# Projecting q, rq and rg in plain fp32 from the raw weights, with a fifth raw slot

**Profile.** One profiled execution on the slowest core, in us unless ns is written; L12 is line 12 of the kernel. 1 busy time (PEld: TensorE's weight loads), 2 busy tenths in 40 slices (PEclk: granted clock), 3 DMA queues, 4 the chain that ended last, 5 costly groups with the idle time before them and its releaser, 6 DMA issues.

```text
span 328.2 us, 4276 instructions; the slowest of 8 cores (320.0 to 328.2 us)
## 1 busy us (share of the span) xinstructions
PE 274.6 (84%) x1330; PEld 214.7 (65%) x1330; DVE 230.3 (70%) x258; ACT 180.6 (55%) x274; POOL 4.2 (1%) x9
## 2 busy tenths in 40 slices
PE   0266999998798699679999739898999997997995
PEld 0024767688586478457678538677888875785883
DVE  0645235287789875897779737865898867969993
ACT  1425145474839209809761035929778647857870
POOL 1020000100000000000000000000000000000000
PEclk9999999999799889999999969787999999999999
DMA  4999999980499856099299999994799999999601
GB/s 71 318 296 289 289 301 303 294 290 21 140 304 293 283 141 245 5 276 330 97 215 286 253 223 348 307 350 163 258 280 302 353 305 334 317 328 330 261 9 64
DMA packets 33581, 81.01 MB, mean 247 GB/s; under 512 B 1872, under 2 KB 11288, under 8 KB 32536
## 3 DMA queue, kind: packets, MB, share of 16 engines
q1 hardware_dynamic: 33216, 80.03, 77.9%
q0 software_dynamic: 240, 0.68, 1.2%
q10 hardware_dynamic: 104, 0.03, 0.1%
HBM read 80.22 MB, written 0.52 MB: 246 GB/s over the span
## 4 chain that ended last, share of the span: by engine, by line
PE 33%; DMA 25%; DVE 16%; ACT 13%; issue 8%; SPq 3%; DVEq 0%; ACTq 0%
DMA raw<-in_w_mlp 11%; DMA raw<-in_w_ada 10%; PE ps L457 10%; PE ps L459 9%; PE ps L461 9%; ACT ht_f L897 4%; DMA raw<-in_w_out 4%; DVE lo L1129 3%; ACT hi L856 3%; DVE acc L1212 2%; PE ps L543 2%; DVE acc L1200 2%; DVE stg L1162 1%; DVE rinv L1160 1%; SPq L385 1%
## 5 line engine op out<-in xcount | busy, mean ns | idle before, releaser
L1129 DVE TENSOR_TENSOR lo<-raw,hi 128x1024 fp32r<-128x1024 f32 x86 | 101.5, 1220 | 22.1 <-ACT hi L856 22.1
L856 ACT ACTIVATE hi<-raw 128x1024 fp32r<-128x1024 f32 x86 | 85.9, 1054 | 35.2 <-DMA raw<-in_w_out 16.7
L457 PE MATMUL ps<-wkv_hi,ht_hi 128*128 128x512 f32 x128 | 43.2, 420 | 1.9 <-DVE ht_lo L1173 1.8
L459 PE MATMUL ps<-wkv_lo,ht_hi 128*128 128x512 f32 x128 | 40.6, 399 | 0.0
L461 PE MATMUL ps<-wkv_hi,ht_lo 128*128 128x512 f32 x128 | 40.0, 394 | 0.0
L457 PEld LDWEIGHTS ps<-wkv_hi,ht_hi 128*128 128x128 f32 x128 | 23.0, 195 | 9.7 <-issue 6.3
L459 PEld LDWEIGHTS ps<-wkv_lo,ht_hi 128*128 128x128 f32 x128 | 24.8, 193 | 5.6
L461 PEld LDWEIGHTS ps<-wkv_hi,ht_lo 128*128 128x128 f32 x128 | 24.5, 192 | 5.5
L457 PE MATMUL ps<-hi,h_hi 128*128 128x512 f32 x64 | 25.6, 401 | 1.2 <-DVE lo L1129 0.7
L461 PE MATMUL ps<-hi,h_lo 128*128 128x512 f32 x64 | 25.0, 391 | 0.0
L459 PE MATMUL ps<-lo,h_hi 128*128 128x512 f32 x64 | 24.9, 390 | 0.0
(11 more groups left out here) (183 smaller groups left out, 416.1 us busy)
## 6 DMA issues: line engine op xcount, KB each, us to landing
raw<-in_w_mlp SPq DMA_DIRECT2D x32, 1024.0 KB, 17.6
raw<-in_w_ada SPq DMA_DIRECT2D x32, 512.0 KB, 9.8
raw<-in_w_ada SPq DMA_DIRECT2D x8, 1024.0 KB, 11.7
raw<-in_w_in SPq DMA_DIRECT2D x7, 1024.0 KB, 12.5
wkv_f<-in_w_in SPq DMA_DIRECT2D x8, 512.0 KB, 13.2
stg<-x_later SPq DMA_DIRECT2D x5, 512.0 KB, 9.2
raw<-in_w_out SPq DMA_DIRECT2D x4, 512.0 KB, 11.6
raw<-in_w_out SPq DMA_DIRECT2D x2, 1024.0 KB, 13.6
```

Of the source, the lines that this page charges most:

```text
L457: pe.matmul(b, thi, w, start=first, stop=False)
L459: pe.matmul(b, thi, w, start=False, stop=False)
L856: act.activation(hi_half(n), raw_half(n), ACT.Copy).then_inc(s_whi, 1)
L1129: dve.tensor_tensor(lo_half(n), raw_half(n), hi_half(n).bitcast(F32), ALU.subtract).then_inc(s_wlo, 1)
```

**Timings so far.**

| what | value |
|---|---|
| median of three runs | 329.35 us |
| profiled execution, time | 329.82 us |
| its span (slowest core) | 328.2 us |
| TensorE / VectorE / ScalarE busy | 274.6 / 230.3 / 180.6 us |
| DMA moved | 81.01 MB, mean 247 GB/s |
| VectorE low parts of weights (L1129), 86 | 101.5 us, 1220 ns each |
| ScalarE high parts of weights (L856), 86 | 85.9 us, 1054 ns each |

**Computes.**

```python
h = rms_norm(x, norm1_g) * (1.0 + scale1) + shift1      # scale, shift, gate: c_act @ w_ada + b_ada
aq, ak, av, rq, rk, rv, rg = jnp.split(h @ w_in, offsets, axis=-1)
attn = sliding_window_sink_attention(aq, ak, av, q_norm_g, k_norm_g, sinks)
ret = multiscale_retention(rq, rk, rv, rg, ret_norm_g)  # state over all earlier chunks
x = x + gate1 * (jnp.concatenate([attn, ret], axis=-1) @ w_out)
h = rms_norm(x, norm2_g) * (1.0 + scale2) + shift2
x = x + gate2 * (jnp.square(jax.nn.relu(h @ w_mlp1)) @ w_mlp2)
```

**Patch.** The projections of q, rq and rg are each eight plain fp32 matmuls of 512 columns, which read the landed weights and an fp32 copy of the own block (`own_f`), in place of 24 fp32r passes on split parts. Their twelve high and twelve low parts are no longer made. ScalarE makes the fp32 copy in eight steps in the first stage. Of the three rooms for high parts that exist from the start, one now holds `own_f` and the other two together are a fifth raw slot, used by units ahead of ("mod2", 5); all three are rooms for high parts again from w_out on.

```diff
--- before.py
+++ after.py
@@ -67,7 +67,15 @@
 N_HALVES = 2 * len(WEIGHTS)
 RAW_EARLY, RAW_LATE = 4, 4
 HI_EARLY, HI_FIRST, HI_LATE = 3, 2, 5
-FIRST_GATE = 10
+EXTRA = RAW_EARLY + RAW_LATE
+OWN_HALVES = range(2, FIRST_OUT)
+N_SPLIT = N_HALVES - len(OWN_HALVES)
+
+
+def split_no(n):
+
+    assert n not in OWN_HALVES
+    return n if n < OWN_HALVES[0] else n - len(OWN_HALVES)
 
 
 def ring_slots(users, spans):
@@ -82,8 +90,11 @@
     return slots, before
 
 
-RAW_SLOT, RAW_BEFORE = ring_slots(len(STREAM), [(0, len(STREAM))] * RAW_EARLY + [(STREAM.index(("up", 0)), len(STREAM))] * RAW_LATE)
-HI_SLOT, HI_BEFORE = ring_slots(N_HALVES, [(0, N_HALVES)] * HI_EARLY + [(0, FIRST_GATE)] * HI_FIRST + [(FIRST_OUT + 3, N_HALVES)] * HI_LATE)
+RAW_SLOT, RAW_BEFORE = ring_slots(len(STREAM), [(0, len(STREAM))] * RAW_EARLY + [(STREAM.index(("up", 0)), len(STREAM))] * RAW_LATE
+                                  + [(0, STREAM.index(("mod2", 5)))])
+EXTRA_LAST = STREAM[max(_n for _n, _slot in enumerate(RAW_SLOT) if _slot == EXTRA)]
+HI_SLOT, HI_BEFORE = ring_slots(N_SPLIT, [(split_no(FIRST_OUT), N_SPLIT)] * HI_EARLY + [(0, split_no(FIRST_OUT))] * HI_FIRST
+                                + [(split_no(FIRST_OUT + 3), N_SPLIT)] * HI_LATE)
 UNIT = {u: n for n, u in enumerate(STREAM)}
 
 
@@ -231,7 +242,8 @@
         RAWS = [room(8) for _ in range(RAW_EARLY)]
         HIS = [room(4) for _ in range(HI_EARLY)]
 
-        RAWS += [WKV + 8 * KB * i for i in range(RAW_LATE)]
+        own_f = at("own_f", [KT, P], HIS[0])
+        RAWS += [WKV + 8 * KB * i for i in range(RAW_LATE)] + [HIS[1]]
         HIS += [MIXA, PRT] + [WKV + 32 * KB + 4 * KB * i for i in range(HI_LATE)]
         HID = WKV + 52 * KB
         hid = at("hid", [2, HALF], HID)
@@ -275,7 +287,7 @@
         s_cid, s_vrow, s_misc, s_own = sem("c_and_identity_loaded"), sem("vectors_loaded"), sem("misc_loaded"), sem("own_loaded")
         s_xf = [sem(f"first_blocks_loaded_{j}") for j in range(X_PARTS)]
         s_x = [sem("block_loaded_even"), sem("block_loaded_odd")]
-        s_raw = [sem(f"raw_loaded_{i}") for i in range(RAW_EARLY + RAW_LATE)]
+        s_raw = [sem(f"raw_loaded_{i}") for i in range(EXTRA + 1)]
         s_wkv = [sem(f"wkv_loaded_{k}") for k in range(KT)]
         s_brow, s_gain = sem("gate_bias_loaded"), sem("gain_loaded")
         s_out = sem("out_stored")
@@ -328,7 +340,19 @@
             return lo_slot[RAW_SLOT[UNIT[unit_of(n)]]][:, n % 2, :]
 
         def hi_half(n):
-            return hi_slot[HI_SLOT[n]][:, :]
+            return hi_slot[HI_SLOT[split_no(n)]][:, :]
+
+        def wait_read(eng, u):
+
+            user, j = u
+            if user == "mod1":
+                eng.wait_ge(s_unit, j + 1)
+            elif user == "mod2":
+                eng.wait_ge(s_acc0, j + 1)
+            elif user == "gate":
+                eng.wait_ge(s_acc1, j + 1)
+            else:
+                eng.wait_ge(s_used, 2 * WEIGHTS.index(u) + 2)
 
         def wait_raw(eng, u):
 
@@ -365,16 +389,8 @@
                 name, i = u
                 before = RAW_BEFORE[n]
                 if before is not None:
-                    user, j = STREAM[before]
-                    if user == "mod1":
-                        sp.wait_ge(s_unit, j + 1)
-                    elif user == "mod2":
-                        sp.wait_ge(s_acc0, j + 1)
-                    elif user == "gate":
-                        sp.wait_ge(s_acc1, j + 1)
-                    else:
-                        sp.wait_ge(s_used, 2 * WEIGHTS.index((user, j)) + 2)
-                elif RAW_SLOT[n] >= RAW_EARLY:
+                    wait_read(sp, STREAM[before])
+                elif RAW_EARLY <= RAW_SLOT[n] < EXTRA:
                     sp.wait_ge(s_block, BLOCKS)
                 dst, done = raw[RAW_SLOT[n]], s_raw[RAW_SLOT[n]]
                 whole = dst[:, :, :].rearrange("p a b -> p (a b)")
@@ -463,7 +479,7 @@
 
             def wait_half(n):
 
-                pe.wait_ge(s_wlo, n + 1)
+                pe.wait_ge(s_wlo, split_no(n) + 1)
 
             def square_sums(s):
 
@@ -518,11 +534,11 @@
                 for n in range(first, first + 4):
                     if before is not None:
                         before(n - first)
-                    wait_half(n)
+                    if n % 2 == 0:
+                        wait_raw(pe, unit_of(n))
                     for j in range(2):
                         k = 2 * (n - first) + j
-                        mm = passes((ps[:, bank, :],), ht_hi[:, k, 0, :], ht_lo[:, k, 0, :], (hi_half(n)[:, cols(j, HALF)],),
-                                    (lo_half(n)[:, cols(j, HALF)],), k == 0, k == KT - 1)
+                        mm = pe.matmul(ps[:, bank, :], own_f[:, k, :], raw_half(n)[:, cols(j, HALF)], start=(k == 0), stop=(k == KT - 1))
                     mm.then_inc(s_used, 1)
 
 
@@ -849,10 +865,16 @@
             def weight_hi(n):
                 u = unit_of(n)
                 wait_raw(act, u)
-                if HI_BEFORE[n] is not None:
-                    act.wait_ge(s_used, HI_BEFORE[n] + 1)
-                elif HI_SLOT[n] >= HI_EARLY + HI_FIRST:
+                c = split_no(n)
+                slot, before = HI_SLOT[c], HI_BEFORE[c]
+                if before is not None:
+                    act.wait_ge(s_used, (before if before < OWN_HALVES[0] else before + len(OWN_HALVES)) + 1)
+                elif slot >= HI_EARLY + HI_FIRST:
                     act.wait_ge(s_block, BLOCKS)
+                elif slot == 0:
+                    act.wait_ge(s_used, FIRST_OUT)
+                elif slot < HI_EARLY:
+                    wait_read(act, EXTRA_LAST)
                 act.activation(hi_half(n), raw_half(n), ACT.Copy).then_inc(s_whi, 1)
 
             def kv_hi(k):
@@ -866,6 +888,7 @@
                 f, hi = (t[:, k, :, :].rearrange("p a b -> p (a b)") for t in (ht_f, ht_hi))
                 act.activation(f, f, ACT.Identity, bias=shift1[:, k:k + 1], scale=a1[:, k:k + 1]).then_inc(s_ft, 1)
                 act.wait_ge(s_ft, k + 1)
+                act.activation(own_f[:, k, :], ht_f[:, k, 0, :], ACT.Copy)
                 act.activation(hi, f, ACT.Copy).then_inc(s_fhi, 1)
 
             def square(s):
@@ -950,13 +973,9 @@
             square(4)
             root(3)
             values(1)
-            weight_hi(2)
             values(2)
             modulate(3, [0])
-            weight_hi(3)
-            weight_hi(4)
             modulate(3, [1])
-            weight_hi(5)
 
             act.wait_ge(s_used, 2)
             act.activation(kv[:, 1, :], ps[:, B_STATE, 0:2 * P], ACT.Copy)
@@ -973,12 +992,8 @@
             act.activation(qsd[:, :], qss[:, :], ACT.Sqrt, bias=eps[:, :], scale=1.0 / HEAD).then_inc(s_qsd, 1)
             square(5)
             modulate(4)
-            weight_hi(6)
-            weight_hi(7)
-            weight_hi(8)
 
             values(3)
-            weight_hi(9)
             root(5)
             act.wait_ge(s_qkt, 1)
             act.activation(qt[:, :, :].rearrange("p a b -> p (a b)"), ps[:, B_TURN, :], ACT.Copy).then_inc(s_qt, 1)
@@ -1005,14 +1020,10 @@
 
 
             exps(0)
-            weight_hi(10)
-            weight_hi(11)
-            weight_hi(12)
             modulate(5)
             copy_probs(0)
 
             values(4)
-            weight_hi(13)
             root(6)
             attn_hi(0)
             square(7)
@@ -1125,7 +1136,7 @@
                 dve.wait_ge(s_dve, steps[0])
 
             def weight_lo(n):
-                dve.wait_ge(s_whi, n + 1)
+                dve.wait_ge(s_whi, split_no(n) + 1)
                 dve.tensor_tensor(lo_half(n), raw_half(n), hi_half(n).bitcast(F32), ALU.subtract).then_inc(s_wlo, 1)
 
             def mod1_group(g):
@@ -1243,13 +1254,9 @@
             keys(1)
             add_squares(4)
             scale_block(3)
-            weight_lo(2)
             keys(2)
-            weight_lo(3)
             block_lo(3, 0)
-            weight_lo(4)
             block_lo(3, 1)
-            weight_lo(5)
             mod2_row(0)
             scale_block(4)
             link(dve.tensor_scalar(qkg[:, :], vec[:, V_QG:V_QG + 1], HEAD ** -0.5, vec[:, V_KG:V_KG + 1], ALU.mult, ALU.mult))
@@ -1275,13 +1282,9 @@
             kn.then_inc(s_qn, 1)
             add_squares(5)
             mod2_row(1)
-            weight_lo(6)
             block_lo(4, 0)
-            weight_lo(7)
             block_lo(4, 1)
             gate_row(1)
-            weight_lo(8)
-            weight_lo(9)
 
             keys(3)
             scale_block(5)
@@ -1322,14 +1325,10 @@
             biased(0)
             add_squares(6)
             normalise(0)
-            weight_lo(10)
             block_lo(5, 0)
-            weight_lo(11)
             block_lo(5, 1)
             gate_row(2)
-            weight_lo(12)
             mod2_row(3)
-            weight_lo(13)
 
             keys(4)
             scale_block(6)
```

**Forecast.** TensorE's projections and waits from about 80 to 186 us were taken as the path, the end following block 6. The sum 11.6 - 4.3 - 0.3 + 1.5 + 1 = 9.5 us, taken as 9, gave 329.35 to 320.3 us, range 313.5 to 326.5.

**Outcome.** New time over old: 0.9681, so faster.

The change took 320.11 us (median of 4 runs, 318.87 to 320.79) against 329.64 us before (328.78 to 330.15, 4 runs): ratio 0.9681, 95% interval 0.9626 to 0.9735. In these four runs cores 4 to 7 had a granted clock of only 0.89 to 0.93; repeated with all cores between 0.95 and 1.00, the same kernel took 316.08 us (ratio 0.9542, 0.9456 to 0.9628) against 331.53 us of the kernel before, six of whose seven runs there had two to four cores at 0.88 to 0.91; its one run with even clocks took 328.48 us. Against that run and the 329.64 us above, the change is worth 12 to 14 us.

A forecast was written before the change was run, and what follows sets the result against it.

The forecast's parts named there:

- The removed wait: Before the first passes of q, rq and rg, TensorE idles for VectorE's low parts; removing this takes 11.6 us off the path.
- The removed work: Twelve splits fewer: 14.6 us on VectorE and 12.6 us on ScalarE, called partly hidden, with no term in the sum.
- The fp32 matmuls: Projections of q, rq and rg on TensorE: 24 plain matmuls at 0.87 against 0.69 us cost 4.3 us more.
- The fp32 copy of the own block: Eight small ScalarE copies in the first stage cost perhaps 0.3 us of the path, since only the last counts.
- The fifth slot: Fills some DMA idle time before 148 us; given 1 us, since the path there is TensorE's and VectorE's.
- The clock: Granted clock of 0.89 and 0.88 in 80 to 96 and 110 to 124 us; fewer gaps may return 1 to 2 us.
- The end follows block 6: The w_out and w_mlp stream starts behind keys(6) and then fills the queues; the end gains what block 6 gains.
- The other side: Waits return for the blocks' ht_lo and landed rows, 4.3 us of fp32 stay: 333.5 us; chance of slower 0.06.

**Why the prediction came out as it did.**

The forecast was 320.3 us, 9.5 us less by its sum; the first runs took 320.11 us and a repetition with an even clock 316.08 us. The number held, its sum did not. The main cause of the gain is the work of the twelve splits that VectorE and ScalarE no longer do: with them gone, the fp32 matmuls in their place and still four slots, the kernel took 320.0 us against 329.9 us. The fifth slot brought the rest.

- **The removed wait, 11.6 us.** The forecast took TensorE's wait for low parts in front of q, rq and rg as the cost. This step failed. With the fp32 matmuls kept and the splits made beside them for nobody, TensorE waited for no low part and the kernel took 333.6 us; with that wait put back too (10.5 us of it on one core), 334.4 us. The 0.8 us between them lie within the spread of the runs. The wait was a symptom of VectorE being late, and it moved to other steps of VectorE.
- **The removed work, counted as nothing.** The forecast named 14.6 us of VectorE and 12.6 us of ScalarE work, called it partly hidden, and left it out of the sum. This is the main cause. The blocks of the stage from 80 to 140 us are paced by an in-order chain through both engines (ScalarE's fp32 and high part of a block, VectorE's low part, its scaling and its accumulations), and the twelve splits stood inside it. Without them, and with four slots, the kernel took 320.0 us against 329.9 us before, so their removal brought about 10 us, any cost of the fp32 matmuls included. With both parts put back on data that lay ready, waiting for no weight and holding no slot, it took 333.2 us; that is 13 us more than without them, 3 to 4 us of which are the experiment's own scratch rooms or the fp32 matmuls. Between the moments at which VectorE reads the finished projections of block 3 and block 4, the traces of the kernel before and of the change show it part by part: three copies on ScalarE cost 2.8 us, two subtractions on VectorE 2.3 us, and two more subtractions were hidden behind ScalarE.
- **Each part alone.** Twelve subtractions on VectorE alone gave 325.0 us, twelve copies on ScalarE alone 321.5 us: 5.1 + 1.6 us, half of what the pair costs. A part put back alone finds slack that the pair does not. With four slots and no splits VectorE idles 3.2 us for a landed row of w_ada before it reads block 3's projection. From its reading of block 2 to that of block 3 the subtractions alone cost 2.0 us, the copies alone 0.3 us, and both together 5.1 us; in the next step they cost 3.6 and 2.9 us alone and 7.7 us together, where a 1.6 us wait for a scratch room belongs to the experiment. That the row's wait hides the single parts is read from these gaps and was not tested by a run of its own.
- **The fp32 matmuls, 4.3 us more.** The size was right on the engine: eight took 6.87 us, 0.86 us each against an estimated 0.87, and three passes 0.69 us. On the path no cost was found: with three fp32r passes in their place, and no splits, the kernel took 316.7 us against 316.1 us, a comparison that would not show a difference of less than about 4 us; the better sign is that VectorE reads block 6's projection no sooner (160.5 us against 160.2). TensorE then waits 3.1 us for one VectorE step and 0.4 us for another where it waited for none. The two engines are close to balance there. The Trainium skill ("FP8 and Floating Point Precision", TensorE Precision Notes) says that true FP32 is four passes through the array. By the starts of the three passes, 0.23 us each, four would be 0.92 us (an estimate), and this trace shows 0.86 us.
- **The fp32 copy of the own block, 0.3 us.** It cost nothing that shows: block 1's projection is read at 72.1 us before and at 72.1 us in the repetition, behind the first stage.
- **The fifth slot, 1 us.** Mis-sized: it brings about 3 to 4 us (320.0 us without, 316.1 us with it, on two chips). The forecast held that the path there is TensorE's and VectorE's, and so it was, but VectorE itself waited for rows of w_ada: 5.8 us on one core without the slot and none with it, with one row issued 17.8 us earlier. ScalarE's waits for the x of the later blocks, 10.0 us on that core, went away too, but ended before ScalarE had to wait for VectorE anyway.
- **The clock, 1 to 2 us back.** It went both ways. On core 3 the granted clock from 80 to 96 us and from 110 to 124 us rose from 0.89 and 0.88 to 1.00 in the change's first profile, with no TensorE wait left there. What that brought was not measured. But on cores 4 to 7 it was 0.89 to 0.93 as a mean over the whole of those four runs, and 0.95 to 1.00 in the repetition, so this is not the change's doing, nor that of its fp32 matmuls. In the first runs the longest of cores 0 to 3 ended after 311.8 to 316.0 us, the longest of cores 4 to 7 after 317.3 to 319.2 us; the two sets of runs are 4 us apart.
- **The end follows block 6.** This held. The median time at which VectorE reads block 6's projection went from 173.3 to 160.2 us (13.1), the first issue of w_out from 176.3 to 163.2 us (13.1), and the first store from 319.6 to 306.0 us (13.6).
- **The other side** (333.5 us, if the waits come back on other steps and the fp32 cost stays; 329.35 + 4.3 is 333.65) did not come. The kernel with the splits made aside took 333.6 us with TensorE's waits moved to other steps; how far the fp32 cost is in that time stays open.

So the forecast came near because errors cancelled, which is luck: a wait of 11.6 us stood in for work worth about as much, a cost of 4.3 us that did not show stood against a slot that was undervalued by 2 to 3 us, and the lower clock of half the cores in the first runs probably took some 4 us.

**What to carry to other kernels.**

A wait of TensorE for an operand tells which engine is late, not that the operand is the cost: ask what that engine does in order up to there, and count the work taken out of the chain, on all engines that alternate in it, rather than the wait. Work of an engine that is 70% busy on average can be in good part on the path where it sits between two steps of a chain. Two parts of a work, put back one at a time, can each hide behind a wait that the pair fills, so their costs need not add up to that of the pair; and a test kernel that puts work back should first be held against the kernel before, to see what it adds of its own. A spare buffer is worth the waits of the engine on the path for what is issued earlier through it. Read the queue's order for everything that comes sooner, then ask which of the readers was waited for.

**What the runs showed that was not expected.**

- TensorE's busy time hides its slack. In the repeated change core 3 shows TensorE busy 30.00 of 30 us in both stretches (81 to 111 and 111 to 141 us), and yet 4 us less TensorE work there brought nothing that shows. The Trainium skill ("Perfetto Trace Analysis", Identifying the Most-Contended Engine) says that matmul busy share is no good measure of how close this engine is to its limit; this trace agrees.

```profile
81.00:111.00 30.00, 30.00 (x122) 19.88 (x121) 23.79 (x29) 14.22 (x31) 0.00 (x0) 1.00 0.91 289
111.00:141.00 30.00, 30.00 (x137) 21.53 (x136) 23.09 (x28) 19.45 (x43) 0.00 (x0) 1.00 0.81 267
```

  (The stretch, its length, then busy us of TensorE, its weight loads, VectorE, ScalarE and GpSimd, each with its count, the clock, the DMA share, GB/s.)
